# Products of zeros on TensorE ahead of the first projections of a hybrid decoder layer

## The diff under test

TensorE gets 17 more pieces, `P0` to `P16`, of four matmuls each. A piece multiplies `ones` (128x128) by the zeros of `Z[0]` (128x512) into PSUM bank 5. It waits for GpSimd's fourth setup signal and for nothing else. Nobody reads what it writes. Four pieces stand ahead of the first turned block, two behind it, one behind the second, two behind the third, one behind the fourth, and seven between `f1` and `v0`.

```diff
 FIRST = {
     "pe": """
-T-4 T-3 T-2 T-1 f0 f1 v0 v1 q0 q1 f2 T0 T1 v2 f3 v3 j0 j1 j2 ak q2 j3 g0 g1 T2 g2 T3 g3 av q3
+P0 P1 P2 P3 T-4 P4 P5 T-3 P6 T-2 P7 P8 T-1 P9 f0 f1 P10 P11 P12 P13 P14 P15 P16 v0 v1 q0 q1 f2 T0 T1
+v2 f3 v3 j0 j1 j2 ak q2 j3 g0 g1 T2 g2 T3 g3 av q3
 """,
@@
+    if kind == "P":
+        return ("warm", n)
@@
             for piece in plan["pe"]:
                 kind, key = piece[0], piece[1:]
-                if kind == "ut":
+                if kind == "warm":
+                    line.wait_ge(setup["pool"], 4)
+                    for _ in range(4):
+                        mm(ps[BANK_H1][:, 0:512], lhsT=ones[:], rhs=Z[0][:].rearrange("p a h t -> p (a h t)"), start=True, stop=True)
+                elif kind == "ut":
```

## What the kernel has to compute

```python
for l in range(DEPTH):                     # DEPTH = 1; x is (8, 4096, 1024) float32
    u = rmsnorm(h, norm_mix_w[l])
    proj = u @ w_in[l]                     # 1024 -> 2816: HGRN2 q, f, v, gate, attention q, k, v
    hq, hf, hi, hg, att = jnp.split(proj, [...], axis=-1)
    o_hg = hgrn2_chunkwise(q_hg, k_hg, v_hg, log_f)
    o_att = sliding_window_attention_with_sinks(...)
    h = h + jnp.concatenate([o_hg, o_att], axis=-1) @ w_out[l]
    v = rmsnorm(h, norm_ffn_w[l])
    gate = causal_depthwise_conv(v @ w_gate[l], conv_w[l], conv_b[l])
    h = h + (jax.nn.silu(gate) * (v @ w_up[l])) @ w_down[l]
return rmsnorm(h, final_norm_w)
```

## The kernel as it stood

| | us |
|---|---|
| time, median of 3 runs (lowest, highest) | 1460.38 (1459.81, 1460.80) |
| the profiled execution: its own time | 1460.46 |
| its span on the slowest core, core 6 | 1458.9 |
| spans of cores 0 to 7 | 1454.8, 1458.1, 1455.6, 1457.3, 1456.1, 1455.3, 1458.9, 1455.2 |
| mean granted clock of cores 0 to 7 | 0.994, 0.994, 0.994, 0.994, 0.994, 0.996, 0.993, 0.994 |
| TensorE busy, core 6 | 1424.8 (98%) |
| VectorE, ScalarE, GpSimd busy, core 6 | 804.9, 663.0, 600.2 |

### Its profile

How to read it: one execution, slowest core, us unless ns; L and a number is a source line. 1 busy time by engine, 2 the same in 40 slices (tenths; PEclk the granted TensorE clock), 3 DMA queues, 4 the chain that set the end, 5 groups by cost and what they waited for, 6 DMA issues and landing times.

```text
span 1458.9 us, 25445 instructions; the slowest of 8 cores (1454.8 to 1458.9 us)
## 1 busy us (share of the span) xinstructions
PE 1424.8 (98%) x7858; PEld 670.7 (46%) x7858; DVE 804.9 (55%) x1230; ACT 663.0 (45%) x1204; POOL 600.2 (41%) x961
## 2 busy tenths in 40 slices
PE   4999999999999999999999999999999999999998
PEld 2545455454554544444444444444444444444443
DVE  3375665666557575536645644744644644654652
ACT  3886777776778574213313413313322323322322
POOL 3274553645547466215414514424424423422430
PEclk9999999999999999999999999999999999999999
DMA  9966555554646899960051051032023024023002
GB/s 194 189 115 167 124 160 141 121 148 109 178 103 151 171 187 198 176 194 20 1 159 44 1 148 55 1 111 78 15 83 106 15 59 130 15 58 102 30 1 87
DMA packets 125012, 151.20 MB, mean 104 GB/s; under 512 B 93520, under 2 KB 93648, under 8 KB 124880
## 3 DMA queue, kind: packets, MB, share of 16 engines
q1 hardware_dynamic: 117824, 124.40, 31.5%
q0 software_dynamic: 7056, 25.17, 11.0%
HBM read 119.14 MB, written 33.55 MB: 105 GB/s over the span
## 4 chain that ended last, share of the span: by engine, by line
PE 94%; DMA 5%; POOL 0%; issue 0%; SPq 0%; ACT 0%; DVE 0%; ACTq 0%; POOLq 0%; DVEq 0%
PE ps L730 39%; PE ps L740 21%; PE ps L609 15%; PE ps L719 8%; PE ps L640 4%; DMA wd<-w_down 3%; PE ps L691 1%; DMA wi<-w_in 1%; PE ps L701 1%; PE ps L630 1%; PE ps L619 1%; DMA xr<-x 1%; PE ps L661 1%; PE ps L673 0%; PE ps L680 0%; PE ps L650 0%
## 5 line engine op out<-in xcount | busy, mean ns | idle before, releaser
L730 PE MATMUL ps<-uT,wg 128*128 128x512 bf16 x1408 | 318.6, 380 | 3.7 <-DVE actT L1004 3.5
L730 PE MATMUL ps<-uT,wu 128*128 128x512 bf16 x1408 | 317.8, 379 | 0.0
L740 PE MATMUL ps<-wd,actT 128*128 128x512 bf16 x1408 | 309.6, 381 | 3.6 <-DMA wd<-w_down 3.6
L609 PE MATMUL ps<-uT,wi 128*128 128x512 bf16 x1024 | 238.4, 383 | 1.3 <-DVE uT L909 1.3
L740 PEld LDWEIGHTS ps<-wd,actT 128*128 128x128 bf16 x1408 | 138.4, 98 | 172.1 <-issue 8.5
L730 PEld LDWEIGHTS ps<-uT,wg 128*128 128x128 bf16 x1408 | 137.6, 98 | 170.2 <-issue 6.7
L730 PEld LDWEIGHTS ps<-uT,wu 128*128 128x128 bf16 x1408 | 137.2, 98 | 165.5 <-issue 0.7
L1123 POOL TENSOR_SCALAR R<-R,csts 128x512 f32<-128x512 f32 x176 | 166.4, 945 | 86.9 <-ACT R L882 85.8
L876 ACT ACTIVATE R<-ps 128x512 f32<-128x512 f32 x176 | 104.3, 593 | 206.1 <-DVE R L994 142.7
L1004 DVE TENSOR_TENSOR actT<-ps,R 128x512 bf16<-128x512 f32 x176 | 120.2, 688 | 138.9 <-PE ps L730 102.6
L882 ACT ACTIVATE R<-R 128x512 f32<-128x512 f32 x176 | 108.9, 627 | 185.7 <-DVE R L994 145.8
(11 more groups left out here) (118 smaller groups left out, 1517.0 us busy)
## 6 DMA issues: line engine op xcount, KB each, us to landing
xr<-x SPq DMA_DIRECT2D x34, 512.0 KB, 5.0
h_mid<-xr SPq DMA_DIRECT2D x32, 512.0 KB, 4.8
xa<-h_mid SPq DMA_DIRECT2D x32, 512.0 KB, 5.4
xr<-h_mid SPq DMA_DIRECT2D x32, 512.0 KB, 4.5
out<-xr SPq DMA_DIRECT2D x32, 512.0 KB, 2.7
xa<-x SPq DMA_DIRECT2D x30, 512.0 KB, 4.3
wi<-w_in POOLq DMA_DIRECT2D x11, 512.0 KB, 15.3
wg<-w_gate POOLq DMA_DIRECT2D x11, 512.0 KB, 18.5
```

The costliest lines, as they stand in the source:

```text
L609: ins = mm(ps[bank[piece][0]][:, 0:T], lhsT=wt[:, kc, m * P:(m + 1) * P], rhs=uT[t % 2][:, kc, :], start=(kc == 0), stop=(kc == KC - 1))
L730: ins = mm(ps[bank[piece][0]][:, 0:T], lhsT=wbt[w][:, kc, m * P:(m + 1) * P], rhs=vT[:, kc, :], start=(kc == 0), stop=(kc == KC - 1))
L740: ins = mm(ps[bank[piece][0]][:, 0:512], lhsT=actT[:, c, s * P:(s + 1) * P], rhs=wbt[w][:, c % 4, :], start=(c == 0), stop=(c == NFC - 1))
```

## Expected

For its first 37 us TensorE was taken to wait for data and run at a low clock, then never to lack work. Saving 2.9 us on v0 and v1, less some tenths, nets 2.6 us: 1457.8 us, range 1456.0 to 1460.2 us.

## Timing with the edit

Run time stayed within half a per cent, up by 0.28%.

| | before | with the zeros |
|---|---|---|
| time, median of 13 runs each, us | 1460.54 | 1465.80 |
| ratio with its 95% interval | | 1.0028 [1.0019, 1.0038] |
| the profiled execution: its own time | 1460.46 | 1463.82 |
| its span on the slowest core | 1458.9 (core 6) | 1462.2 (core 7) |
| mean span of its eight cores | 1456.4 | 1458.7 |

What follows compares the result with a forecast made beforehand.

Steps and rivals of the forecast that it cites:

- within 0.2%: The whole kernel's time: a change of at most 0.2% either way, chance 0.50, against 0.42 for faster and 0.08 for slower.
- v0 starts as before, and at the full clock: On core 6, v0 still starts with its DMA (30.35 us before), but v0 and v1 run at the full clock.
- The forecast of 2.9 us for core 6: v0 and v1 on core 6: their 16 matmuls take 3.62 instead of 6.49 us, saving 2.9 us.
- The 28 zeros fit into the wait behind f1: Between f1 and v0: 28 products at 226 ns take 6.3 us, from about 23.8 to 30.1 us.
- The way to a slower end: Clock stays low through the zeros: 28 products add 11.3 us, v0 starts at 38 us, time about 1468 us; slower 0.08.
- What v1 ends earlier, the rest ends earlier: From 36.7 us on TensorE is never short of work, so v1's earlier end carries through to the kernel's end.
- The allowance for DMA: At q0, wanting weights 2.9 us sooner from full queues: some tenths of a us off, also for another core ending last.

## Afterwards

### Why the prediction was wrong

The forecast was 1457.8 us in a range of 1456.0 to 1460.2 us, "within 0.2%" likeliest. The kernel became slower: 1.0028 [1.0019, 1.0038] of before (medians of all executions 1465.8 and 1460.5 us).

**The main cause.** The zeros let TensorE finish v0 and v1 sooner (the 16 matmuls behind f0 and f1), and with that the pieces behind them. GpSimd issues the last two tiles of `w_in`, those of g0 to g3 (the gate's projection), behind a piece that hangs on this chain, so they went out sooner too: at 46.56 instead of 48.24 us on core 7. The DMA queues were still full (290 GB/s from 46 to 51 us), and the DMA transpose of k's second block, issued ahead of these tiles, was still in them. The weight packets came between its packets, one of 322 ns to each of 256 B, and the last 49 of its 512 packets took from 51 to 58 us. In these 7 us DMA moved 48 GB/s, against 204 GB/s before. Tile 2 landed 15.7 us after its issue instead of 9.1 us, and TensorE waited 6.9 to 7.6 us for it on three cores and 2.6 us on a fourth. With the zeros kept and that transpose put behind the two tiles, the landing took 9.7 us, the waits fell to 0 to 1.35 us and the kernel took 0.9996 [0.9985, 1.0006] of before. (Loads of x moved with the transpose; they were not tried alone.) Without any zeros and only the tiles issued some 4 us sooner, g0 waited 2.6 to 6.6 us on five cores, and the time was 1.0041 [1.0025, 1.0057] of before. So the loss goes with the zeros in place, and comes without them.

**v0 starts as before, and at the full clock: right for the clock and the gain, not for the start on core 6.** Core 7 started v0 at 30.14 us (before 30.11 us), and from v0 to q0 (the 16 matmuls behind v1) it took 3.4 to 3.5 us on all eight cores, where it took 4.9 to 6.4 us before. The forecast of 2.9 us for core 6 was met there (6.33 less 3.45 us); the mean of the cores is 2.2 us (5.7 less 3.5 us). But on core 6, the core that the sum was done for, v0 got its weights at 32.98 us, where it had started at 30.35 us, and q0 came only 0.25 us sooner. In the mean of the cores v0 started 0.5 us later and q0 1.8 us sooner. Why the early loads came later on some cores isn't known. The matmuls of v0 followed each other every 0.43 us at the low level of 1.2 GHz and about every 0.216 us (3.45 us for 16) at 2.4 GHz. By the Trainium skill, "TensorE: Matmul & The Clock Gate", "Wait — 56ns, not 53.3ns?", 512 columns take 426.7 ns cold and 215.7 ns warm; the trace agrees.

**The 28 zeros fit into the wait behind f1: right.** They took 6.21 us on core 7, from 24.04 us, and v0 followed at once; on the other cores v0 waited another 0.38 to 1.15 us for its weights, so there the zeros held nothing up. The way to a slower end that the prediction named, a clock that stays low through the zeros, did not come about.

**"What v1 ends earlier, the rest ends earlier": this step failed.** It was argued from a TensorE that is never short of work behind 36.7 us. The page of the kernel before shows otherwise. On core 6 TensorE is idle for 3.5 us ahead of products that wait for VectorE (near 571 to 575 us), and for 3.6 us until pieces of `w_down`, the weights of the down projection, land (near 616 to 621 us):

```profile
L730 PE MATMUL ps<-uT,wg 128*128 128x512 bf16 x1408 | 318.6, 380 | 3.7 <-DVE actT L1004 3.5
...
L740 PE MATMUL ps<-wd,actT 128*128 128x512 bf16 x1408 | 309.6, 381 | 3.6 <-DMA wd<-w_down 3.6
```

And at g0 a wait that isn't there says nothing of how near it was. On core 6 before, tile 2 was issued at 49.66 us and landed 7.6 us later, at 57.3 us, and g0 began at 59.1 us: 1.9 us of room. On the other seven cores it was 0.2 to 1.5 us. A head start of 2.9 us, or of the 1.8 us that q0 had, is more than that on nearly every core, even had the tile landed when it did before.

**The allowance for DMA was put on the wrong transfer, and was too small.** Some tenths of a us were taken off since q0 would want its weights sooner and since another core might end last. q0 waited on no core; g0 waited 6.9 to 7.6 us on the worst, and the clock, fallen in that wait, took 1.75 us more (5.36 less 3.61 us on core 7). Core 5 ended at 1462.0 us where it had ended at 1455.3 us.

**The slowest core decides.** In the profiled executions the mean span of the cores rose by 2.3 us (1458.7 less 1456.4 us) and the longest by 3.3 us (1462.2 less 1458.9 us). The meeting hits some cores, and one is enough.

**What the head start would have been worth.** With the transpose of k's second block put behind the two tiles in both, the kernel with zeros took 1.0001 [0.9992, 1.0011] and the one without 1.0009 [1.0000, 1.0019] of before: about 1 us, not 2.6 us, with intervals that overlap. In their profiles q0 comes 1.6 us sooner with the zeros (34.5 against 36.1 us), g0 0.7 us sooner (57.0 against 57.7 us), as its tiles land only just in time. The first product of the down projection comes 1.8 us sooner (603.6 against 605.5 us), but behind the waits for `w_down` 0.7 us is left (652.0 against 652.7 us), and from there every core takes the same 805 us to its end. These are means of one profile each, and differences of under 1 us between them are no more than hints. With the two tiles held until the transpose had landed, the kernels with and without zeros began g0 at 60.6 and 60.5 us, and nothing of the head start was left.

What isn't settled is why some cores are hit and others not. Of the four that waited under 1 us, three issued the tiles at 47.7 to 49.4 us, but core 0 issued them at 45.98 us and still waited only 0.40 us. Nor was it tried whether the zeros in front of f0 are needed, or the later order of the transpose without the moves of the x loads that came with it.

### What to carry to other kernels

Before an early stage is sped up, follow what its end releases, loads above all, and read in the DMA view what is in the queues at the new moment; a load that goes out sooner can land later. Where a bulk load with a deadline meets a DMA transpose in the queues, try the order: here the transpose behind the landing of the load helped, and the load behind the landing of the transpose did not. An idle time of zero in the trace of before is not room: read the landing against the need, transfer by transfer. And follow a head start to the end of the run: each later wait for a transfer can take a part of it.

### What the runs showed of the hardware

- A DMA transpose and ordinary loads that meet in the queues can hold each other up: from 51 to 58 us 137 packets against 627 before, 48 against 204 GB/s. While this lasted, 4,096 B packets took up to 3,565 ns, where others took 322 ns. The alternating packets form two trains, so by an estimate from their times two of the 16 engines carried them; the records don't name the engine.
- By the Trainium skill, "DMA: Bandwidth & Descriptors", "Queues, rings and completion order", each DMA engine takes turns between the queues that have work for it, a packet at a time. The alternation of records of 256 B and 4,096 B agrees with that, if each record is a packet in the page's sense, which the trace doesn't tell. Why packets outside of the two trains were held for 2 to 3.6 us is open.
- TensorE's granted clock fell to 0.50 after an idle time of 6.9 us and was back at 1.00 by 70 us: 16 matmuls took 5.36 us instead of 3.61 us.
